# Attention by token tile: the second tile's scores, output and norm between the first tile's expert picks, on one Trainium2 core

## The chip, the cores and the metric

The kernel runs on one core of one Trainium2 chip. The number is device time in microseconds (us), of which three runs of the kernel before gave 1419.67, 1422.13 and 1423.77; their median is 1422.13.

## What is computed

256 tokens of width 1024, float32, go through two blocks (cut to what the change touches):

```python
# first block
x = x + rwkv7_time_mix(rms_norm(x, norm_a), ...)
k, v = shared_kv(x)                      # RMS norm, product, head norm and rotary on k
q, gate = rms_norm(x, norm_b) @ w_in_b   # 16 heads of 64; head norm and rotary on q
p = softmax(where(kpos <= qpos, q @ k.T / 8, NEG))   # one block of 256 keys: plain causal attention
x = x + ((p @ v) * silu(gate)) @ w_out_b
# second block, 16 meta tokens in front: recurrent branch and attention on n1 @ w_in, then experts
n1 = rmsnorm(h, norm1_g)
h = h + (sigmoid(g_rnn) * y_rnn + sigmoid(g_att) * y_att) @ w_out
# experts, for each token: 8 heads x 16 picks out of 16384 rows
coef = softmax(ts) * gelu(u[idx] . x2)
h = h + sum(coef * v[idx])
out = rmsnorm(h, final_g)[16:]
```

A token of the first tile (tokens 0 to 127) never looks at a key of the second tile.

## The kernel before

Four stages write one program: `time_mix`, `moba` (the first attention), `second_mix` (both branches of the second block) and `experts`. The tokens are two tiles of 128. Weights come from one packed tensor through a ring of eight slots of 512 KB; SyncE (the SP queue) issues them in the order of use, each when the panel eight places ahead of it in that order has been used. A matrix panel is eight 128x128 matmuls per tile.

`moba` handles both tiles together: keys, queries, values (`vb`, two halves of four loads), then a loop over eight pairs of heads. In a pair TensorE makes the scores of both tiles (lines 1518 and 1520), two parts of the gate product (1505), transposes the probabilities of the pair before (1527) and weighs the values (1543). VectorE masks and divides (1725 to 1744), ScalarE does exponentials and the gate's sigmoid. Then come the output panels of the first tile (`first_out`, 1557), those of the second (`project_out`, 1591), and beside these additions, squares and the norm of the first tile (1602 to 1802).

`second_mix` has a first pass for tile 0, written out whole, and a second pass for tile 1, which is a generator on each engine. `experts` puts these generators between its picks. A pick is one indirect gather on GpSimd: for each of 128 partitions a row of 2048 numbers (u and v side by side), 1 MB in all, into one of several places (`seat`). VectorE multiplies u with the token (3193), ScalarE makes the coefficient and a diagonal matrix (3034 to 3050), TensorE adds coefficient times v into two banks, a pair of picks at a time (2915), and gives the place free (`used`). 256 picks: 128 for the first tile's tokens, then 128 for the second's. `advance(i)` runs the generator of an engine before pick i: TensorE is ahead of the pick by 3, has a credit of `RATE` weight panels per pick, and starts at `START`, seven picks before the first. A generator that yields a name and a lag goes on only that many picks after TensorE made the named thing. Places: six from the start, a seventh (where the recurrent gate's weights were) from pick `GATED`, the rest from pick `LATER`. The end of the second pass must lie well before pick 128.

## Time and profile before

| | |
|---|---|
| median of three runs | 1422.13 us |
| profiled execution, its own time | 1427.83 us |
| its span, first to last instruction | 1426.0 us |
| PE, DVE, ACT busy in the span | 1188.5, 886.7, 508.4 us |
| moved by DMA | 414.93 MB, of these 269.50 MB gathers |

Engines are PE (TensorE), DVE (VectorE), ACT (ScalarE), POOL (GpSimd) and SP (SyncE). Of 40 equal slices of the span the profile gives the busy share of PE and of the DMA engines in tenths, and the rate:

```profile
PE   7999998999999999999897878986666665656564
DMA  8344100243324586779999999999999999999995
GB/s 314 129 150 148 47 3 3 76 158 122 119 89 131 196 301 214 238 266 399 365 421 413 394 393 379 421 420 423 413 425 425 423 426 424 424 425 426 425 425 245
```

Slice 19 begins at 642 us, about where the gathers begin. Left of it PE is full and the DMA engines are not; right of it it is the other way round.

### The profile page before, as it was taken

Reading aid. Unit: us, or ns where it says so; the run is one execution under the profiler, and the core shown is the slowest. Engines: PE = TensorE matmul, PEld = TensorE weight load, DVE = VectorE, ACT = ScalarE, POOL = GpSimd, SP = SyncE. Lnnn points to the kernel's source line nnn. Section 1 sums busy time; section 2 is a strip of 40 time slices with the busy share of each in tenths; the row PEclk is TensorE's granted clock in tenths of the full one; section 3 lists DMA queues with packets and bytes.
Section 4 is the critical chain, followed back from the end, with each engine's and each line's share of the span. In section 5 each row is a group of like instructions: output and inputs, shape, how many; then the busy total and the mean of one; then the engine's idle time right before and its main releaser. Section 6 shows DMA issues by size and latency. Waiting matters only on the chain.

```text
span 1426.0 us, 23109 instructions
## 1 busy us (share of the span) xinstructions
PE 1188.5 (83%) x8702; PEld 795.0 (56%) x8702; DVE 886.7 (62%) x2284; ACT 508.4 (36%) x1526; POOL 287.5 (20%) x269
## 2 busy tenths in 40 slices
PE   7999998999999999999897878986666665656564
PEld 4445798987479988998675544754122222222111
DVE  7526766556563563147585487566777787777654
ACT  1214222211262143122442476324344444344334
POOL 0000000000000000001231334322354344443440
PEclk9899999999999999999998989998678778787867
DMA  8344100243324586779999999999999999999995
GB/s 314 129 150 148 47 3 3 76 158 122 119 89 131 196 301 214 238 266 399 365 421 413 394 393 379 421 420 423 413 425 425 423 426 424 424 425 426 425 425 245
DMA packets 82960, 414.93 MB, mean 291 GB/s; under 512 B 10847, under 2 KB 15327, under 8 KB 49761
## 3 DMA queue, kind: packets, MB, share of 16 engines
q0 software_dynamic: 37152, 269.50, 45.6%
q1 hardware_dynamic: 45554, 143.69, 28.4%
q8 instruction: 70, 1.15, 0.3%
q14 instruction: 40, 0.33, 0.1%
q10 hardware_dynamic: 144, 0.26, 0.0%
HBM read 412.36 MB, written 1.06 MB: 290 GB/s over the span
## 4 chain that ended last, share of the span: by engine, by line
PE 46%; DMA 30%; DVE 6%; issue 3%; ACT 3%; POOL 2%; POOLq 0%; DVEq 0%; ACTq 0%
DMA row<-peer_in,arena 14%; PE bank L1893 12%; DMA arena<-peer_in,arena 12%; PE bank L2915 7%; DMA ring<-stream_in 4%; PE bank L1425 3%; PE bank L1505 2%; PE bank L2803 2%; PE bank L1482 2%; PE bank L846 2%; PE bank L2081 2%; PE bank L655 1%; PE bank L645 1%; POOL arena L3235 1%; DVE arena L3193 1%
## 5 line engine op out<-in xcount | busy, mean ns | idle before, releaser
L2915 PE MATMUL bank<-arena 128*64 128x512 f32 x808 | 321.6, 765 | 153.1 <-ACT arena L3050 153.1
L3193 DVE CUSTOM_DVE_ANT_0 arena<-arena 128x1024 f32<-128x1024 f32 x202 | 246.6, 1224 | 153.7 <-DMA arena<-peer_in,arena 150.8
L3235 POOL DMA_INDIRECT arena<-peer_in,arena x202 | 219.7, 1088 | 561.3 <-PE bank L2915 371.2
L2915 PEld LDWEIGHTS bank<-arena 128*64 128x64 f32 x808 | 76.5, 160 | 323.1 <-issue 319.7
L1893 PE MATMUL bank<-arena,ring 128*128 128x128 f32 (+1 forms) x1984 | 239.8, 281 | 13.3 <-DMA ring<-stream_in 11.7
L1893 PEld LDWEIGHTS bank<-arena,ring 128*128 128x128 f32 x1984 | 232.2, 194 | 27.6 <-issue 14.5
L3034 ACT ACTIVATE arena<-arena 128x2 f32<-128x2 f32 (+1 forms) x130 | 26.4, 203 | 393.6 <-DVE arena L3193 393.5
L3038 ACT ACTIVATE arena<-arena 128x1 f32<-128x1 f32 x256 | 85.4, 380 | 4.3
L3043 ACT ACTIVATE arena<-arena 128x1 f32<-128x1 f32 x256 | 84.1, 375 | 6.8 <-DVE arena L3199 6.4
L2803 PEld LDWEIGHTS bank<-arena,ring 128*128 128x128 f32 x512 | 65.8, 209 | 34.6 <-issue 29.3
L2915 PE MATMUL bank<-row,arena 128*64 128x512 f32 x112 | 71.5, 774 | 7.1 <-ACT arena L3050 7.1
L3050 ACT ACTIVATE arena<-cst,arena 128x64 f32<-128x64 f32 x256 | 75.9, 334 | 0.2
L2803 PE MATMUL bank<-arena,ring 128*128 128x128 f32 x512 | 71.6, 298 | 3.0 <-DVE arena L2556 3.0
L2665 POOL COPY arena<-wide 64x1152 f32<-64x1152 f32 x2 | 2.3, 1142 | 354.6 <-DVE wide L2419 354.5
L2915 PE MATMUL bank<-cst,arena 128*64 128x512 f32 x104 | 60.6, 713 | 0.6 <-ACT arena L3050 0.6
L496 PE MATMUL bank<-ring,arena 128*128 128x512 f32 x128 | 57.6, 613 | 0.0
L3193 DVE CUSTOM_DVE_ANT_0 row<-row,arena 128x1024 f32<-128x1024 f32 x28 | 34.3, 1225 | 26.5 <-DMA row<-peer_in,arena 26.4
L1425 PE MATMUL bank<-arena,ring 128*128 128x256 f32 x224 | 49.5, 379 | 0.0
L1425 PEld LDWEIGHTS bank<-arena,ring 128*128 128x128 f32 x224 | 42.5, 190 | 8.3 <-issue 2.9
L3193 DVE CUSTOM_DVE_ANT_0 cst<-cst,arena 128x1024 f32<-128x1024 f32 x26 | 31.8, 1224 | 23.0 <-DMA cst<-peer_in,arena 22.9
L1691 DVE RECIPROCAL arena<-arena 128x512 f32<-128x512 f32 x8 | 26.8, 3353 | 29.8 <-ACT arena L1619 29.8
L496 PEld LDWEIGHTS bank<-ring,arena 128*128 128x128 f32 x128 | 25.4, 198 | 32.8 <-issue 32.8
(395 smaller groups left out, 1856.6 us busy)
## 6 DMA issues: line engine op xcount, KB each, us to landing
ring<-stream_in SPq DMA_DIRECT2D x243, 512.0 KB, 4.7
ring<-stream_in SPq DMA_DIRECT2D x16, 384.0 KB, 5.6
arena<-peer_in,arena POOLq DMA_INDIRECT x202, 19.9
row<-rows_in SPq DMA_DIRECT2D x4, 512.0 KB, 18.2
ring<-stream_in SPq DMA_DIRECT2D x16, 128.0 KB, 7.4
cst<-cst_in SPq DMA_DIRECT2D x1, 1900.0 KB, 17.0
row<-rows_in POOLq DMA_DIRECT2D x2, 512.0 KB, 6.0
cst<-rg_w_in SPq DMA_DIRECT2D x1, 1024.0 KB, 6.7
```

Source lines behind the costliest of these rows:

```text
L496: mm = nc.tensor.matmul(banks[t][:, :], mix[name][:, k, t * P:(t + 1) * P], slot[:, i * 512:(i + 1) * 512], start=k == 0, stop=k == KT - 1)
L846: mm = nc.tensor.matmul(bank, slot[:, k * P:(k + 1) * P], kT[:, k, t * P:(t + 1) * P], start=k == 0, stop=k == KT - 1)
L1425: mm = nc.tensor.matmul(bank[:, (m % 2) * T:(m % 2 + 1) * T], slot[:, k * P:(k + 1) * P], src[:, k, :], start=k == 0, stop=k == KT - 1)
L1482: mm = nc.tensor.matmul(banks[t][:, :], xn["kb"][:, k, t * P:(t + 1) * P], slot[:, i * 512:(i + 1) * 512], start=k == 0, stop=k == KT - 1)
L1893: mm = nc.tensor.matmul(bank[:, at:at + width], slot[:, first + k * cols:first + (k + 1) * cols], src[:, k, :], start=k == 0, stop=k == kt ...
L2803: mm = nc.tensor.matmul(bank[:, i * P:(i + 1) * P], slot[:, k * P:(k + 1) * P], n2[t][:, k, :], start=k == 0, stop=k == KT - 1)
L2915: return nc.tensor.matmul(core.banks[2 * t + b][rows_of(j), :], diag[i % ND], places[seat[i]][:, D + b * 512:D + (b + 1) * 512], start=Fal ...
L3038: nc.scalar.activation(act_out[:, i:i + 1], act_out[:, i:i + 1], ACT.Tanh, bias=steep, scale=steep).then_inc(*activated.up())
L3043: nc.scalar.activation(act_out[:, i:i + 1], act_out[:, i:i + 1], ACT.Identity, bias=share, scale=share).then_inc(*coef_ready.up())
L3050: nc.scalar.activation(diag[i % ND], cst("halves"), ACT.Copy, scale=act_out[:, i:i + 1])\
L3193: ins = nc.vector.tensor_tensor_reduce(out=row, in0=row, in1=X2[t][i % 2], scale=STEEP, scalar=0.0, op0=ALU.mult, op1=ALU.add, accum_out=d ...
L3235: pool.indirect_dma_start(out=places[seat[i]], out_offset=None, in_=g.names["peer"], in_offset=bass.IndirectOffsetOnAxis(ap=index[:, i:i + ...
```

## The change

The first attention is cut by tile. In `moba` the loop over pairs now makes scores, probabilities and output for tile 0 alone; tile 1's second half of values comes after the output panels of tile 0 (its four loads are read again). The keys, queries and gate of tile 1 and the values of tile 0 are written to a tensor in DRAM (`spill`, four DMAs of 512 KB on the POOL queue) and brought back later to other places of the arena. A new generator, `late_pass`, does the rest of tile 1: 25 steps of scores, mask, exponential, division, transposition and weighing, then eight output panels (their weights read again), residual, and its norm. It stands in front of the second pass, so between the picks of tile 0.

The first norm of tile 0 keeps its chain, without the second tile's panels beside it. In `experts`: `RATE` 1.2 becomes 2.0; a seventh place is there from the start, the one of the recurrent gate's weights, dropped at pick 40, when SP loads these weights again after waiting for the last pick that used it; it comes back at pick 64 instead of 16; `LATER` 112 becomes 116; the routing of the second tile's first unit is put off to the last three pairs of unit 6.

```diff
         for half in range(2):
-            banks = [claim(pe, ("vb", t, half)) for t in range(TT)]
+            ts = range(TT - half)
+            for t in ts:
+                claim(pe, ("vb", t, half))
             for kp in range(KT // 2):
...
         def scores(j):
-            banks = [claim(pe, ("s_b", 2 * j + p), p) for p in range(2)]
...
+            for p in range(2):
+                key = ("s_b", 2 * j + p)
+                bank = claim(pe, key, p)
+                rows = slice(p * HD, (p + 1) * HD)
+                nc.tensor.matmul(bank[:, 0:P], rotated["qb"][rows, 0, j, :], rotated["kb"][rows, 0, j, :], start=True, stop=True).then_inc(*full(key))
...
+        rest_of_values((0, 1))
+        pe.wait_ge(g.summed_c.handle, 1)
+        bank = claim(pe, ("ss_c", 0))
+        nc.tensor.matmul(bank[:, 0:NM + P], cst("ones"), g.squares_c[:, 0, :], start=True, stop=True).then_inc(*full(("ss_c", 0)))
+        rest_of_values((2, 3))
...
+        def late_pass():
+
+            pe.wait_ge(brought.handle, 64)
+            copied(pe, ("vb", 1, 1))
+            for i in range(H + 9):
+                if i < H:
+                    late_scores(i)
+                if 5 <= i < H + 5:
+                    late_turn(i - 5)
+                if i >= 9 and i % 2:
+                    late_weigh((i - 9) // 2)
+                g.at["late", i] = g.now
+                yield ("late", i), 1
+            for n in range(2):
+                copied(pe, ("o_b1", n))
+            for m in range(KT):
+                late_out(m)
+                yield 1.0
+            yield ("out_b", 1, 1), 4
+            pe.wait_ge(squared_late.handle, 2)
...
-        for m in range(KT):
-            key = ("out_b", 1, m)
             bank = claim(pe, key)
-            project_out(bank[:, 0:P], m, 1).then_inc(*full(key))
...
+        kept = [(rotated["kb"][:, 1, :, :], rotated_up, 4), (rotated["qb"][:, 1, :, :], rotated_up, 8)]
+        for n, (src, signal, count) in enumerate(kept):
+            pool.wait_ge(signal.handle, count)
+            pool.dma_start(tiles(g.spill[n], P), src).then_inc(*spilled.dma())
+        for half in range(2):
+            copied(pool, ("vb", 0, half))
+        pool.dma_start(g.spill[2], V[0]).then_inc(*spilled.dma())
+        copied(pool, ("gateb", "pair", 3))
+        pool.dma_start(tiles(g.spill[3], P), tiles(gate, T)[:, :, P:T]).then_inc(*spilled.dma())
+
+    def bring(pool):
+
+        pool.wait_ge(spilled.handle, 64)
+        pool.wait_ge(g.rnn_ready[0].handle, 1)
+        pool.dma_start(late(0, D), g.spill[0]).then_inc(*brought.dma())
+        pool.dma_start(late(D, D), g.spill[2]).then_inc(*brought.dma())
+        filled(pool, ("att", 3, 0))
+        pool.dma_start(late(2 * D, D), g.spill[1]).then_inc(*brought.dma())
+        pool.dma_start(late(3 * D, D), g.spill[3]).then_inc(*brought.dma())
...
-    START, RATE = -7, 1.2
+    START, RATE = -7, 2.0
+    LATE_ROUTE = 5
...
-    GATED, LATER = 16, 112
+    DROPPED, GATED, LATER = 40, 64, 116
...
+            yield from g.late["pe"]
             yield from g.later["pe"]
...
+                steps = 5 if n == 0 else 3
+                if n == HP - 2:
+                    steps = 0 if q < LATE_ROUTE else 8
...
+        core.load_weights(sp, g.stream, core.slot_no["again", ("gr", 0)])
+        sp.wait_ge(used.handle, gates_wait)
+        g.load_gates(sp)
         core.load_weights(sp, g.stream, len(core.slots))
```

The order on PE, in the loop over pairs of heads of the first attention, one pair in the middle; before: scores of both tiles, gate, transposes, gate, weighing.

```order
L1518 MATMUL bank<-arena 128x128 x2
L1520 MATMUL bank<-arena 128x256 x2
L1505 MATMUL bank<-arena,ring 128x256 x4
L1527 MATMUL bank<-cst,arena 128x128 x6
L1505 MATMUL bank<-arena,ring 128x256 x4
L1543 MATMUL bank<-arena 64x256 x2
L1543 MATMUL bank<-arena 64x128 x2
```

Now, the same pair (1541 scores, 1527 gate, 1548 transposes, 1560 weighing):

```order
L1541 MATMUL bank<-arena 128x128 x2
L1527 MATMUL bank<-arena,ring 128x256 x4
L1548 MATMUL bank<-cst,arena 128x128 x2
L1527 MATMUL bank<-arena,ring 128x256 x4
L1560 MATMUL bank<-arena 64x128 x2
```

The second tile's scores, two thirds of the transposes and two thirds of the weighed columns are gone; both gate parts stay whole.

The order on PE from the last routing product before the first pick to the first weighed pair (2915). Before: mixer panels of the second pass (1893 and 1915) and the two matmuls that start the sum (2846).

```order
L2816 MATMUL bank<-arena 128x128 x2
L1893 MATMUL bank<-arena,ring 128x128 x64
L1915 MATMUL bank<-arena,ring 128x128 x8
L1893 MATMUL bank<-arena,ring 128x128 x24
L2846 MATMUL bank<-arena,cst 128x512 x2
L1893 MATMUL bank<-arena,ring 128x128 x24
L2915 MATMUL bank<-arena 64x512 x8
```

Now, from the same product on (1635 late scores, 1643 transposes, 1655 weighing, 3005 the sum's start, 3075 the weighed pair):

```order
L2975 MATMUL bank<-arena 128x128 x2
L1635 MATMUL bank<-arena 128x128 x12
L1643 MATMUL bank<-cst,arena 128x128 x2
...
L1655 MATMUL bank<-arena 64x128 x4
L3005 MATMUL bank<-arena,cst 128x512 x2
L1635 MATMUL bank<-arena 128x128 x2
L1643 MATMUL bank<-cst,arena 128x128 x2
L1635 MATMUL bank<-arena 128x128 x2
L1643 MATMUL bank<-cst,arena 128x128 x2
L1655 MATMUL bank<-arena 64x128 x4
L3075 MATMUL bank<-arena 64x512 x4
```

Fifteen weight panels stood before the first pair; now twelve steps of the late attention do, with no weights; the first late output panel stands before pick 14, and the first panel of the second pass before pick 26. From there four panels stand in most pairs, where two or three did.

The order on SP, from the load of the keys on. Before:

```order
L3241 DMA arena<-keys_in 128x256
L3242 DMA row<-rows_in 128x1024
L371 DMA ring<-stream_in 128x1024 x49
```

Now:

```order
L3408 DMA arena<-keys_in 128x256
L3409 DMA row<-rows_in 128x1024
L371 DMA ring<-stream_in 128x1024 x34
L2820 DMA cst<-rg_w_in 128x2048
L371 DMA ring<-stream_in 128x1024 x25
```

The second load of the gate weights stands in the row of the ring; it waits for the 35th use, and the 87 later weight loads are behind it.

## Rows read from the trace of the kernel before

**Rows 1.** Windows: stretch, length, busy us of PE, PEld, DVE, ACT, POOL, clock, DMA share, GB/s.

```profile
386.00:434.00 48.00, 48.00 (x306) 37.08 (x304) 30.58 (x142) 29.76 (x84) 0.00 (x0) 1.00 0.29 91
...
570.00:610.00 40.00, 39.36 (x350) 38.22 (x349) 6.37 (x22) 3.63 (x14) 0.00 (x0) 1.00 0.72 241
...
641.00:674.00 33.00, 29.49 (x246) 28.02 (x247) 24.78 (x85) 8.95 (x25) 5.74 (x6) 1.00 1.00 399
674.00:710.00 36.00, 30.40 (x200) 22.87 (x199) 22.16 (x65) 15.77 (x46) 9.38 (x10) 0.91 0.93 376
...
830.00:873.00 43.00, 36.44 (x223) 20.84 (x225) 35.64 (x119) 37.77 (x143) 18.72 (x16) 0.96 0.96 367
...
1200.00:1300.00 100.00, 63.72 (x253) 25.12 (x251) 77.33 (x208) 40.95 (x152) 43.86 (x40) 0.83 1.01 425
```

**Rows 2.** Timeline, first gather of the picks: start, us, engine, line, operation, idle before.

```profile
641.19 1.01 POOL L3235 DMA_INDIRECT arena<-peer_in,arena  x1 [159.20 <-DVE arena L3117]
```

**Rows 3.** Chain of waits through attention and output: start us, us, what.

```profile
361.54 3.43 PE bank L1482 x8
...
385.57 0.42 PE bank L1518 x4
...
394.32 0.42 PE bank L1518 x4
394.74 0.43 PE bank L1520 x4
395.18 1.92 PE bank L1505 x8
397.10 0.65 PE bank L1527 x6
397.75 1.73 PE bank L1505 x8
399.48 0.80 PE bank L1543 x8
...
432.69 1.34 PE bank L1557 x12
...
447.98 8.93 PE bank L1591 x80
...
467.14 17.30 PE bank L1893 x144
...
1417.59 1.96 PE bank L2915 x8
```

**Rows 4.** Timeline of the first tile's norm, 448 to 464 us.

```profile
448.01 0.69 DVE L1783 TENSOR_TENSOR res<-res,bank 128x512 f32<-128x512 f32 x1 [6.46 <-PE bank L1557]
...
450.74 0.31 DVE L1788 TENSOR_TENSOR arena<-arena 128x144 f32<-128x144 f32 x1
...
459.70 1.28 ACT L1671 ACT_TABLE_LOAD   x1
...
463.60 1.23 PE L1915 MATMUL bank<-arena,ring 128*128 128x128 f32 x8 [1.08 <-DVE arena L1776]
```

**Rows 5.** Timeline of DVE in one softmax of the first attention.

```profile
396.17 0.42 DVE L1725 CUSTOM_DVE_ANT_0 arena<-bank,cst 128x256 f32<-128x256 f32 x1
...
398.24 0.15 DVE L1741 RECIPROCAL small<-small 128x2 f32<-128x2 f32 x1
398.43 0.55 DVE L1744 TENSOR_SCALAR arena<-arena,small 128x128 f32<-128x128 f32 x2
```

**Rows 6.** DMA: packets, MB and share of a queue; issues, KB each, us to landing.

```profile
q0 software_dynamic: 37152, 269.50, 45.6%
...
ring<-stream_in SPq DMA_DIRECT2D x243, 512.0 KB, 4.7
...
cst<-rg_w_in SPq DMA_DIRECT2D x1, 1024.0 KB, 6.7
```

**Rows 7.** Chain of waits: the last gather's landing.

```profile
1393.72 20.96 DMA arena<-peer_in,arena
```

More of the change, by code:

```diff
@@ L1582, in _ @@
-        copied(pe, ("o_b", 3))
+                gate_part(next(parts))
+            if 1 <= i <= H // 2:
+                turn(i - 1)
+            if i < H // 2:
+                gate_part(next(parts))
+            elif i == H // 2:
+                copied(pe, ("o_b", 0))
+                for m in range(2):
+                    first_out(m, range(4))
+            if i == 2:
+                copied(pe, ("vb", 0, 0))
+                copied(pe, ("vb", 0, 1))
+            if i >= 2:
+                weigh(i - 2)
@@ new lines, in _, with late_scores @@
+        rest_of_values((0, 1))
[3 more added lines that the diff above has]
+        rest_of_values((2, 3))
+        def late_scores(h):
+            key = ("s_b1", h)
+            bank = claim(pe, key, 4 + h % 2)
+            rows = slice(h % 2 * HD, (h % 2 + 1) * HD)
+            for kt in range(TT):
+                mm = nc.tensor.matmul(bank[:, kt * P:(kt + 1) * P], Q_LATE[rows, h // 2, :], K_LATE[kt][rows, h // 2, :], start=True, stop=True)
+            mm.then_inc(*full(key))
@@ new lines, in late_out @@
+        def late_out(m):
+            key = ("out_b", 1, m // 4)
+            source = ("again", ("out_b", m))
+            if m % 4 == 0:
+                claim(pe, key)
+            bank = core.banks[core.bank_at[key][0]]
+            slot = core.weights(pe, source)
+            for k in range(KT):
+                mm = nc.tensor.matmul(bank[:, m % 4 * P:(m % 4 + 1) * P], slot[:, k * P:(k + 1) * P], OT_LATE[:, k, :],
+                                      start=k == 0, stop=k == KT - 1)
+            if m % 4 == 3:
+                mm.then_inc(*full(key))
+                core.used_by(source, key)
+                g.at[key] = g.now
+            else:
+                mm.then_inc(*core.used_now(source))
@@ new lines, in late_pass @@
+        def late_pass():
[17 more added lines that the diff above has]
+            pe.wait_ge(squared_late.handle, 2)
+            key = ("ss_c", 1)
+            bank = claim(pe, key)
+            for m in range(KT):
+                mm = nc.tensor.matmul(bank[:, 0:P], cst("ones"), SQ_LATE[:, m, :], start=m == 0, stop=m == KT - 1)
+            mm.then_inc(*full(key))
+            g.at[key] = g.now
+            yield key, 4
@@ new lines, in late_pass @@
+        def late_pass():
+            dve.wait_ge(brought.handle, 64)
+            for i in range(H + 9):
+                yield ("late", i), 1
+                if 1 <= i < H + 1:
+                    mask(i - 1, 1)
+                if 3 <= i < H + 3:
+                    divide(i - 3, 1)
+                if i == 17:
+                    late_gated(0)
+            late_gated(1)
+            for quad in range(2):
+                key = ("out_b", 1, quad)
+                yield key, 2
+                bank = filled(dve, key)
+                at = x[:, 4 * quad:4 * quad + 4, P:T]
+                nc.vector.tensor_tensor(at, at, tiles(bank[:, :], P), ALU.add).then_inc(*free(key))
+            yield ("ss_c", 1), 3
+            copied(dve, ("ss_c", 1))
+            lk(nc.vector.reciprocal(g.rstd_c[:, first:S], g.rstd_c[:, first:S]))
+            for j in range(KT):
+                nc.vector.scalar_tensor_tensor(out=g.second_in[1][:, j, :], in0=x[:, j, P:T], scalar=vec("norm1", j),
+                                               in1=g.rstd_c[:, first:S], op0=ALU.mult, op1=ALU.mult).then_inc(*g.normed_c.up())
@@ L3000, in front @@
         def front():
+            yield from g.late["act"]
             yield from g.later["act"]
@@ L3166, in front @@
         def front():
+            yield from g.late["dve"]
             yield from g.later["dve"]
```

401 lines of the change are left out of this document (216 added, 185 removed).

## The prediction, made before the changed kernel had run

> **What bounds the kernel now.** I read the windows first. In the pick stretch 1200 to 1300 us the DMA engines are full (share 1.01) at 425 GB/s, while PE is busy for 63.72 us, DVE for 77.33 us and GpSimd issues only 40 gathers in 100 us [rows 1]: 2.5 us per pick, which is the 1.05 MB of a gather (269.50 MB for 256 [rows 6]) divided by that rate. No engine is the bound there; bytes are. At the other end, from 386 to 434 us, in the first attention, the DMA share is 0.29 and PE is busy 48.00 of 48.00 us [rows 1]; the mixer of the first tile is alike (39.36 of 40 us, 241 GB/s) [rows 1]. So the program has two halves: a head that TensorE bounds, which ends with the first gather at 641.19 us [rows 2], and a pick phase that the DMA engines bound. Work that leaves the head makes the first gather earlier one for one. Bytes that enter the pick phase cost their time at 425 GB/s, and compute that enters it costs nothing as long as it leaves the DMA engines something to do. They are not quite full everywhere: 399 GB/s in 641 to 674, 376 in 674 to 710, and 367 in 830 to 873, where the attention steps of the second mixer's second tile stand between the picks [rows 1]. Against 425 that is 2.0, 4.1 and 5.9 us of empty DMA time (length times the missing share).
>
> Then the chain of waits through the head, to see what each removed piece occupies on PE [rows 3], the timeline of the norm between attention and mixer [rows 4] and of one softmax on DVE [rows 5].
>
> **The head: what is removed.**
> Values. One load of the wide value weights gives both tiles 3.43 us on PE [rows 3]. In the second half the second tile now comes only after the output panels, so four loads lose half each: 4 x 1.715 = 6.9 us. The rotations that stand between these loads have their DVE work done in gaps, and only the first is needed by the first scores.
> Attention stage. It runs from 385.57 to 432.69, 47.1 us. A pair of heads costs 0.42 + 0.43 (scores) + 1.92 + 1.73 (two gate parts) + 0.65 (six transposes) + 0.80 (weighing) = 5.95 us [rows 3]. Of this 0.43 of the scores goes, two of six transposes stay (0.22), and one third of the weighed columns (0.27): 0.42 + 3.65 + 0.22 + 0.27 = 4.56 us. The stage becomes 4.07 (no turn, no weighing yet) + 4.29 + 6 x 4.56 + 0.22 = 35.9 us, 11.2 less. The pair is now so short that ScalarE shows: a gate's sigmoid stands between exponentials every second pair, with a table load of 1.28 us on each side (the size is in [rows 4]), and I put 0.8 us of stall at each of four. That leaves 8.2 us.
> Output and norm. From the first out-panels' end at 447.98 to the mixer's second panel at 467.14 are 19.2 us [rows 3]; in them PE makes the second tile's panels while DVE mixes two tiles' additions and squares. Now only the first tile's chain is there: addition to the tree's end is 448.01 to 451.05, 3.0 us; PE is at two value loads meanwhile (half of 2 x 3.43 = 3.4 us), so the ones matmul stands at 3.4 us and takes 0.4; table load to first mixer matmul is 459.70 to 463.60, 3.9 us [rows 4]. That is 7.7 us. The norms then pace the first panel: 3.5 us before, with the second tile's additions and sum between (0.9 us), so 2.6 us. 10.3 us instead of 19.2: 8.9 less. The other two value loads (3.4 us) fit beside square root and reciprocal. The output panels of the first tile keep their 64 matmuls.
> Sum: 6.9 + 8.2 + 8.9 = 24.0 us. The first gather should be issued near 617 us.
>
> **The head: what is added.** Four spills of 0.5 MB go out while the DMA share is 0.29 [rows 1]: nothing; the waits for them at the mixer's start are for transfers issued some 15 us earlier. Four value slots are loaded a second time (2.1 MB), in a stretch where PE leaves 10 us between. The copies are brought back (2.1 MB), two when the recurrent part is done, two late in the output panels; at 241 GB/s in 570 to 610 [rows 1] there is room for 2.1 MB in 11 us. I cost all at nothing; if the ring of eight slots does not cover them it is up to 5 us (2.1 MB at 425 GB/s). GpSimd issues these in front of the gathers; its queue is otherwise idle there.
>
> **The pick phase: bytes.** The eight output panels are loaded again, 512 KB each, and the gate weights once more, 1024 KB [rows 6]: 4.19 + 1.05 = 5.24 MB, at 425 GB/s 12.3 us. Nothing can hide it where the engines are full, except the empty time named above.
> The Trainium skill, DMA: Bandwidth & Descriptors, Specifications, gives about 358 GB/s as what the memory can feed one core. By that the same bytes would be 14.6 us. The trace disagrees: 425 GB/s is held for 100 us [rows 1], and the sum goes by the trace.
>
> **The pick phase: empty DMA time.** The first tile now starts with 7 places instead of 6, and 25 steps of the late attention run one per pick; 12 stand on PE before it touches the first pair, where before fifteen weight panels stood. A step costs DVE a masking of 0.42 us, a reciprocal of 0.15, a scaling (two thirds of 0.55) and small operations and gaps, 1.25 us in all [rows 5]. A pick costs it 77.33/40 = 1.93 us with its share of routing [rows 1], and 0.25 more in the first unit, where routing goes faster: 3.4 us against 2.47 us of DMA per gather. Over 12 picks that is 11 us, less three weight slots that load meanwhile (1.6 MB, 3.7 us): 7.5 us. The same stretch had 2.0 + 4.1 us of it before, so 1.5 us is added. Bounds: -3 (the seventh place and a sooner first pair refill the queue better) and +8 (the 3.4 us hold for all 20 picks and the ring hides none).
> SyncE now stands still before it reloads the gate weights, until pick 34 is weighed; behind it are all weights of the ring from the gate panels on. The eight slots in front last PE through the pairs of picks 30 and 32, with nothing refilled: about 22 us to the end of pair 34, of which six gathers and two late slots fill 17.5. I take 4 us of empty time (0 if the ring lags, since then it has loads outstanding; 8 if it was full). PE then waits for 1.5 MB, but with the DMA engines full, which costs nothing more.
> The second mixer's attention moves from picks 34 to 56 to picks 56 to 80, again with 7 places, since the place of the gate weights comes back at gather 64: its 5.9 us stay. The panels run at up to 2.0 per pick instead of 1.2; the last query routing of the first tile is squeezed into three pairs: 0.5 us. Together +6 us, bounds -2 and +16.
>
> **The sum.** -24.0 + 12.3 + 6.0 = -5.7 us. The profiled execution took 1427.83 us, 5.7 above the median of the runs, 1422.13. Profiled I expect 1422.1, and as a median 1416.4 us.
>
> **Rivals.**
> A, the forecast: the head gives more than bytes and gaps take. 1416.
> B, slower: PE sets the pace of the panels. Where four panels stand in a pair, PE needs 1.96 us for the pair [rows 3] and 4 x 1.79 us (8.93 for five panels [rows 3]) = 9.1 us; DMA needs 4.94 for two gathers and 4.94 for 2.1 MB of panels, 9.9 us. Before, it was at most three panels, 7.3 us against 8.6. It decides from 0.8 us of waiting per pair on, or from a granted clock of 0.91 instead of 1.00, which is what 674 to 710 shows [rows 1]. At 1 us in each of 14 such pairs: 1430. Against it: 410 to 420 GB/s is usual where panels are plenty, and idle PE there is waiting for panels, not for clock.
> C, the head gives less: the ring delays the mixer by the 5 us above, and the chain scores, mask, exponential, division holds the pair at 5 us, which takes 4 more. Head 15 us, so 1425, no change. For it: DVE is busy 30.58 and ScalarE 29.76 of 48 us there before [rows 1], and ScalarE's gate work does not shrink. Against it: every row of the pair in the chain is PE's [rows 3].
> D, faster: the gaps do not grow, because the seventh place and prefetched output panels keep the queue full: -24 + 12.3 - 2: 1408. Against it is the load of DVE.
> That the change would not do what it says is excluded for the head by the order of the instructions; for the picks it only half does it, with half of the late steps in front of the first pair.
>
> **Numbers.** A 0.45, B 0.20, C 0.20, D 0.15. A's own range is 1410 to 1421. About 0.3% (4.3 us) is what a measurement of this kernel can tell from no change, so faster means under 1417.9. A lies under it with 0.40 of its 0.45, D wholly: faster 0.55. No change: 0.05 of A, 0.15 of C, 0.02 of B, 0.22. Slower: 0.05 of C, 0.18 of B, 0.23. The range for 8 of 10 goes from D's centre less its uncertainty, 1405, to B's, 1431.
>
> **What would show it.** Right: first gather at 614 to 620 us; pair of heads at 4.5 to 5 us on PE with scores, one turn pair and weighing alone; panels' end to mixer's second panel 10 to 11 us; from first gather to last landing 15 to 22 us longer than before, where it is 1393.72 + 20.96 - 641.19 = 773.5 us [rows 2, 7]. A dip of the DMA rate to 330 to 370 GB/s over the 30 us after PE's first weighed pair, and one of a few us shortly before the second load of the gate weights. B would show as PE busy above nine tenths, GpSimd waiting on PE, and under 400 GB/s around picks 26 to 54. C would show as PE waiting on DVE or on the ring before 617 us. The forecast is wrong if the head shortens by less than 18 us or the pick phase grows by more than 24.

## The result, and the profile after

The changed kernel takes 1446.47 us (median of 4 runs, 1443.91 to 1449.80), the kernel before in the same session 1421.33 (4 runs, 1419.67 to 1423.77): ratio 1.0177, interval 1.0149 to 1.0205. It is slower by 25 us where 5.7 less was forecast; the forecast had the wrong sign, and the time lies 15 us above its range.

The profiled execution of the changed kernel took 1443.91 us (span 1442.1). One thing must be known before two traces are laid side by side. In a stretch whose instructions are the same in both kernels, before's profiled execution ran for a while at the lower clock: from 50 to 61 us the granted clock was 0.51 there and PE got through 15 matmul instructions, in the changed one's it was 1.00 and 27. (From 40 to 50 us it was 0.86 in the one and 1.00 in the other.) Windows of before, and of after:

```profile
50.00:61.00 11.00, 11.00 (x15) 4.36 (x14) 5.14 (x6) 2.39 (x4) 0.00 (x0) 0.51 0.00 0
```

```profile
50.00:61.00 11.00, 11.00 (x27) 4.95 (x26) 9.46 (x8) 1.56 (x3) 0.00 (x0) 1.00 0.27 87
```

From there on the same work stands 7.84 us later in before's trace: value weights are used at 361.54 there [rows 3], at 353.70 after (below). All comparisons of points in time take off these 7.84 us.

**The head is 28.2 us shorter.** The chain of waits of after, values to the second block's mixer (start us, us, what):

```profile
345.12 6.87 PE bank L1493 x16
...
353.70 3.43 PE bank L1493 x8
...
370.87 0.42 PE bank L1541 x4
...
388.56 0.42 PE bank L1541 x4
388.98 1.93 PE bank L1527 x8
390.90 0.22 PE bank L1548 x2
391.12 1.73 PE bank L1527 x8
392.85 0.37 PE bank L1560 x4
...
407.58 1.79 PE bank L1573 x16
...
422.65 3.44 PE bank L1493 x8
...
431.55 17.30 PE bank L2053 x144
```

A pair of heads is 0.42 + 1.93 + 0.22 + 1.73 + 0.37 = 4.67 us, all of them PE's, and no pair is longer. The attention stage, from the first scores to the first output panel, is 407.58 - 370.87 = 36.7 us against 47.1 [rows 3]. From the first out panels' end to the mixer's second panel are 431.55 - 422.65 = 8.9 us against 19.2. The first gather is issued at 605.17, where before it was 641.19 - 7.84 = 633.35 [rows 2].

**The pick phase is 52.9 us longer.** The end of the chain in after:

```profile
1409.35 22.19 DMA arena<-peer_in,arena
```

From the first gather to this landing are 1431.54 - 605.17 = 826.4 us, before 773.5 [rows 2, 7]. So -28.2 + 52.9 = +24.7 us. The loss lies in the first 112 of 256 gathers. The issue of a gather (the first is number 0), in us after the first:

| gather | 7 | 16 | 32 | 48 | 64 | 80 | 112 | 255 |
|---|---|---|---|---|---|---|---|---|
| before | 37 | 70 | 127 | 197 | 244 | 294 | 400 | 753 |
| after | 29 | 58 | 119 | 212 | 286 | 338 | 453 | 804 |

The changed kernel is ahead up to gather 32 and falls back from 40 on: 42 us behind at 64, 53 at 112. From 112 on both take 351 to 353 us. That it is ahead at first is no gain: the weights that before loaded in this time come later here. The DMA engines say it more sharply. Windows of after (length, busy us of PE, PEld, DVE, ACT, POOL, clock, DMA share, GB/s):

```profile
605.00:620.00 15.00, 11.02 (x48) 8.19 (x48) 13.87 (x63) 9.08 (x29) 6.67 (x7) 0.66 0.98 387
620.00:640.00 20.00, 17.34 (x88) 9.88 (x89) 17.09 (x63) 9.12 (x33) 2.87 (x4) 0.75 0.49 188
640.00:665.00 25.00, 16.80 (x106) 9.00 (x105) 16.45 (x56) 9.81 (x36) 8.16 (x7) 0.86 0.74 281
...
680.00:700.00 20.00, 18.87 (x132) 15.89 (x133) 9.27 (x26) 4.75 (x17) 3.53 (x4) 0.88 0.76 276
750.00:770.00 20.00, 16.09 (x116) 11.76 (x115) 15.75 (x53) 6.83 (x24) 5.06 (x5) 1.00 0.78 296
828.00:862.00 34.00, 24.75 (x173) 21.36 (x174) 18.79 (x54) 8.41 (x26) 5.02 (x4) 0.85 0.66 247
1200.00:1300.00 100.00, 64.08 (x248) 25.39 (x248) 79.62 (x224) 40.32 (x149) 42.80 (x40) 0.83 1.01 425
```

Length times the share missing to 425 GB/s gives the empty DMA time: 11.2 us in 620 to 640, 8.5 in 640 to 665, 7.0 in 680 to 700, 6.1 in 750 to 770, 14.2 in 828 to 862. Over the whole pick phase, from the first gather's issue to the last one's landing, it is 66.1 us against 25.5 before, 40.6 more (to about 1 us, since the rates are whole numbers). The whole phase of after, and of before:

```profile
605.17:1431.54 826.37, 594.34 (x3238) 341.77 (x3238) 560.84 (x1590) 345.86 (x1180) 275.09 (x256) 0.85 0.96 391
```

```profile
641.19:1414.68 773.49, 567.84 (x2932) 310.01 (x2934) 540.65 (x1497) 328.95 (x1129) 282.11 (x256) 0.84 1.00 411
```

In the five windows PE is busy for 0.87, 0.67, 0.94, 0.80 and 0.73 of the time, and DVE for 0.85 in the first of them, so no one engine is full in all. The window from 1200 to 1300 is as before [rows 1]: where nothing stands between the picks, the two kernels are alike.

What empties them is seen at GpSimd, which issues the gathers. Timeline of POOL, after:

```profile
634.31 0.94 POOL L3402 DMA_INDIRECT arena<-peer_in,arena  x1 [20.64 <-PE bank L3075]
...
658.24 1.68 POOL L3402 DMA_INDIRECT cst<-peer_in,arena  x1 [10.77 <-PE bank L3075]
```

All seven places are taken at 612.73, the eighth gather waits 20.64 us for PE's first pair, and others wait 10.77 us at 658 and 13.74 us at 689. But a long wait for a place is not enough to empty the DMA engines. Before, with six places, the seventh gather waited 28.16 us for PE's first pair, and the rate from 641 to 674 us was still 399 GB/s [rows 1]. The difference is what else was there to move. POOL's timeline of before, and SyncE's queue in that wait:

```profile
676.61 0.94 POOL L3235 DMA_INDIRECT arena<-peer_in,arena  x1 [28.16 <-PE bank L2915]
```

```profile
644.71 30.13 SPq L371 DMA_DIRECT2D ring<-stream_in  x15
```

PE went through weight panels there, so the ring emptied and fifteen loads went out. In after PE goes through late steps, which use no weights; the ring is full, and SyncE issues three loads in 37.6 us:

```profile
603.17 37.61 SPq L371 DMA_DIRECT2D ring<-stream_in  x3
```

What holds PE back before the wait at 658 is in the chain of waits, after:

```profile
638.70 8.07 DMA arena<-peer_in,arena
646.80 1.25 DVE arena L3358 x2
...
653.07 0.61 DVE arena L1913
...
653.81 1.12 PE bank L1655 x8
...
661.46 10.12 DMA arena<-peer_in,arena
```

PE's late weighing (L1655) claims a bank that DVE's gate product (L1913) empties, and stands still for 7.6 us until 653.81. In DVE's order that product stands behind a product of a pick (L3358), which waits until 646.80 for a gather to land, and then behind DVE's own work: that product, routing, a mask, a second product of a pick and a scaling, from 646.80 to 653.07. So about 1 us of PE's stand is the landing and the rest DVE's busy time. The pairs behind PE's stand wait too, and with them the places that the next gathers need. It is a ring of waits: landing, DVE, PE, place, gather. The waits of PE from 605 to 761 us, after (line, for whom, us in total, times, longest):

```profile
PE bank L1670 <- DVE arena L1913: 8.7, 1, 8.7
...
PE bank L1655 <- DVE arena L1913: 7.6, 1, 7.6
PE bank L1635 <- DVE small L1863: 5.9, 3, 3.8
```

Before the first pair (632.33 us) no landing is in the chain. DVE waits for 0.2 us in all from 605 to 634 us; the chain runs through its routing and masks up to 622.27 us and then through PE, which has no idle time from 624.50 to 634.31 us. Before the last of the five windows the landings weigh more. DVE stands 5.92 us for one, with the second mixer's recurrence (L2644) behind it, and PE stands 10.22 us for that. Timelines of DVE and PE, after:

```profile
826.33 1.23 DVE L3358 CUSTOM_DVE_ANT_0 arena<-arena 128x1024 f32<-128x1024 f32 x1 [5.92 <-DMA arena<-peer_in,arena]
```

```profile
833.09 6.36 PE L2053 MATMUL bank<-arena,ring 128*128 128x128 f32 x32 [10.22 <-DVE arena L2644]
```

SyncE's queue from 735 to 770 us, and then PE's timeline:

```profile
SPq L2820 <- PE bank L3075: 20.4, 1, 20.4
```

```profile
775.70 3.54 PE L2053 MATMUL bank<-arena,ring 128*128 128x128 f32 x15 [9.60 <-DMA ring<-stream_in]
```

SyncE stands 20.4 us before the second load of the gate weights; PE has used up the ring and waits 9.6 us for the first weights behind it.

The page's list of issues, after, has 255 ring loads of 512 KB where before had 243 [rows 6], the gates' weights twice, and 4.2 MB of copies out and back.

### The profile page after: what moved, and what is told of

It is laid out like the page before. It is cut to its first block, busy times and chain, and to the rows that moved or that the text cites. A ratio compares the mean times of both kernels' runs of the same rounds, so it can differ in the third digit from the quotient of the medians.

```text
span 1442.1 us, 23325 instructions
## 1 busy us (share of the span) xinstructions
PE 1180.6 (82%) x8780; PEld 802.2 (56%) x8780; DVE 885.7 (61%) x2303; ACT 514.5 (36%) x1537; POOL 285.1 (20%) x277
## 4 chain that ended last, share of the span: by engine, by line
PE 48%; DMA 26%; DVE 10%; issue 3%; ACT 2%; POOL 1%; POOLq 0%; SPq 0%; DVEq 0%; ACTq 0%
DMA arena<-peer_in,arena 22%; PE bank L2053 15%; PE bank L3075 7%; PE bank L1440 3%; DVE arena L3358 3%; PE bank L1527 2%; PE bank L1493 2%; PE bank L846 2%; DMA ring<-stream_in 2%; PE bank L645 1%; PE bank L655 1%; PE bank L2236 1%; POOL arena L3402 1%; PE bank L1670 1%; DMA row<-peer_in,arena 1%
## 5 line engine op out<-in xcount | busy, mean ns | idle before, releaser
L3075 PE MATMUL bank<-arena 128*64 128x512 f32 x816 | 296.0, 735 | 135.0 <-ACT arena L3211 135.0
L3358 DVE CUSTOM_DVE_ANT_0 arena<-arena 128x1024 f32<-128x1024 f32 x204 | 248.9, 1225 | 178.3 <-DMA arena<-peer_in,arena 176.4
L3402 POOL DMA_INDIRECT arena<-peer_in,arena x204 | 216.8, 1063 | 424.4 <-PE bank L3075 356.1
L2053 PE MATMUL bank<-arena,ring 128*128 128x128 f32 (+1 forms) x1984 | 237.5, 281 | 25.7 <-DMA ring<-stream_in 13.8
L2053 PEld LDWEIGHTS bank<-arena,ring 128*128 128x128 f32 x1984 | 231.8, 195 | 37.2 <-issue 20.4
L3075 PEld LDWEIGHTS bank<-arena 128*64 128x64 f32 x816 | 72.6, 157 | 269.8 <-issue 266.8
L3075 PE MATMUL bank<-row,arena 128*64 128x512 f32 x112 | 66.3, 724 | 28.7 <-ACT arena L3211 28.7
L2962 PE MATMUL bank<-arena,ring 128*128 128x128 f32 x512 | 68.4, 291 | 0.0
L3075 PE MATMUL bank<-cst,arena 128*64 128x512 f32 x96 | 57.1, 727 | 0.8 <-ACT arena L3211 0.8
L3358 DVE CUSTOM_DVE_ANT_0 row<-row,arena 128x1024 f32<-128x1024 f32 x28 | 34.3, 1224 | 36.3 <-DMA row<-peer_in,arena 35.9
L3402 POOL DMA_INDIRECT row<-peer_in,arena x28 | 29.2, 1044 | 103.2 <-PE bank L3075 100.7
L3075 PEld LDWEIGHTS bank<-row,arena 128*64 128x64 f32 x112 | 15.0, 153 | 54.7 <-issue 53.9
```

Source lines behind the costliest of these rows:

```text
L2053: mm = nc.tensor.matmul(bank[:, at:at + width], slot[:, first + k * cols:first + (k + 1) * cols], src[:, k, :], start=k == 0, stop=k == kt ...
L2962: mm = nc.tensor.matmul(bank[:, i * P:(i + 1) * P], slot[:, k * P:(k + 1) * P], n2[t][:, k, :], start=k == 0, stop=k == KT - 1)
L3075: return nc.tensor.matmul(core.banks[2 * t + b][rows_of(j), :], diag[i % ND], places[seat[i]][:, D + b * 512:D + (b + 1) * 512], start=Fal ...
L3358: ins = nc.vector.tensor_tensor_reduce(out=row, in0=row, in1=X2[t][i % 2], scale=STEEP, scalar=0.0, op0=ALU.mult, op1=ALU.add, accum_out=d ...
L3402: pool.indirect_dma_start(out=places[seat[i]], out_offset=None, in_=g.names["peer"], in_offset=bass.IndirectOffsetOnAxis(ap=index[:, i:i + ...
```

## The experiments

Each was run beside the kernel before, and its ratio is to that kernel; differences "to the changed kernel" are between medians, of which one alone is uncertain by about 4 us. W and P in the expectations are two theories: W, mine after the result, that waits leave the DMA engines empty; P, rival B of the prediction, that PE with four panels in a pair sets the pace. The prediction's own theory, that bytes set the pick phase, is called the bytes theory. (W in e1 counts 38.6 us of empty time; the windows above give 40.6.) The table behind c4 has the gathers' issue times of the versions that matter most.

**e1, no seventh place at the start.** Six places until pick 64, the gates' weights stay and are loaded once.

```diff
-        order, uses, latest = list(range(len(free_now) + 1)), ...
+        order, uses, latest = list(range(len(free_now))), ...
...
-        sp.wait_ge(used.handle, gates_wait)
-        g.load_gates(sp)
```

> The changed kernel without the seventh place at the start: the gate weights are loaded once and stay until gather 64. Theory W (the pick phase grew by 51 us: 12.3 for bytes, 38.6 for DMA time left empty, of it 19.5 around the late attention, 6 where SyncE stands before the second load of the gate weights, 14 where PE stands for the recurrent branch with six places): 1.05 MB less is 2.5 us, the stand of SyncE goes, 6 us, and the late attention has six places instead of seven, which costs 1 to 5 us: 1439 to 1444. Rival P (PE, with four panels in a pair, sets the pace, and the waits only show it): the panels are the same, so only the bytes count, 1444.

Measured: 1453.41 us (1450.72 to 1459.81), ratio 1.0239 [1.0196, 1.0283]: 7 us more than with the seventh place, though 1.05 MB less are loaded (2.5 us) and SyncE doesn't stand. Both theories had said it would be faster. Gathers 16 and 32 are issued at 67 and 142 us instead of 58 and 119. The seventh place is worth more than it costs, a first sign that bytes alone don't set the pace here.

**e3, the gates' place back at pick 48** instead of 64.

```diff
-    DROPPED, GATED, LATER = 40, 64, 116
+    DROPPED, GATED, LATER = 40, 48, 116
```

> The changed kernel with the place of the gate weights back from gather 48 instead of 64, so seven places stand while PE waits for the recurrent branch. W: one more gather is in flight and VectorE is not held up by a landing before it does the recurrence: 5 to 10 of the 14 us go, 1437 to 1442. P: nothing, 1446.

Measured: 1440.48 us (1440.21 to 1443.35), ratio 1.0143 [1.0109, 1.0178], 6.0 less, as W had it and P had not. The window that answers to after's 828 to 862 has 330 GB/s instead of 247:

```profile
828.00:863.00 35.00, 27.79 (x184) 21.85 (x184) 21.48 (x60) 13.09 (x37) 5.46 (x4) 0.85 0.86 330
```

**e4, the reload four slots later** in the row of the ring.

```diff
-        core.load_weights(sp, g.stream, core.slot_no["again", ("gr", 0)])
+        core.load_weights(sp, g.stream, core.slot_no["again", ("gr", 4)])
```

> The changed kernel with the second load of the gate weights four slots later in the order of the ring, so the 35th use is over when SyncE comes to it. W: the 6 us of empty DMA time before the load go, and PE's stand for the ring after it too: 1440. P: 1446, since DMA and PE do the same work.

Measured: 1438.02 us (1436.09 to 1443.09), ratio 1.0115 [1.0081, 1.0149], 8.5 less; W had said 1440 and P 1446. SyncE's wait halves, and the window of that place is nearly full. Waits of SyncE's queue from 700 to 780 us, and the window, of e4:

```profile
SPq L2820 <- PE bank L3075: 10.7, 1, 10.7
```

```profile
749.00:769.00 20.00, 20.00 (x154) 15.85 (x153) 15.55 (x51) 6.14 (x22) 6.03 (x5) 1.00 0.99 394
```

**c2, both of these.**

> Both repairs of the rows at once: the place of the gate weights is back from gather 48, and they are loaded again four slots later. Theory W (waits): the gains are of different places and add up, 6 and 8 us: 1432 (1429 to 1436). Rival: they are one gap, since a place more only moves PE's stand; then 1438 as with the later load alone.

Measured: 1437.37 us (1435.3 to 1439.78), ratio 1.0115 [1.0084, 1.0147], 9.1 less and not the 14.5 of the sum: W's number is missed, and the rival's, 1438, is met. Its reason, one gap counted twice, does not show in the traces: in c2 both stretches are better filled, 408 GB/s in 749 to 769 us (297 in the changed kernel) and 314 in 828 to 863. With an error of some 4 us in each difference, the 5.4 us between 9.1 and 14.5 may be noise.

**e8, the late steps empty**, on ACT and DVE as on PE. The panels, the norm, all loads and the pace of one step per pick stay.

```diff
             for i in range(H + 9):
-                if i < H:
-                    late_scores(i)
-                if 5 <= i < H + 5:
-                    late_turn(i - 5)
-                if i >= 9 and i % 2:
-                    late_weigh((i - 9) // 2)
+                if i in (15, 23):
...
                 yield ("late", i), 1
```

> The changed kernel with the 25 late steps empty: scores, masks, exponentials, division, transposes and weighing of the second tile are left out (one matmul stands in for each half of its output); the pace, all loads, the late output panels and the norm stay. W: the 19.5 us go down to 5, since what is left is that no weights are loaded there: 1431. P: PE, DVE and ACT of the steps (50 us of work between 17 picks) were not the limit, panels are: 1442 or more.

Measured: 1431.16 us (1428.75 to 1433.06), ratio 1.0070 [1.0046, 1.0093]: the steps cost 15.3 us, as W had it; P is refuted for them. The eighth gather (number 7) is issued 17 us after the first instead of 29, and the first two gaps are gone. SyncE issues no more weight loads there than in the changed kernel: gathers alone fill the time when PE comes early enough. The gap at the recurrence, before the second attention, stays (second row). The rate is 400 GB/s in 620 to 640 us and 404 in 640 to 665. Windows of e8:

```profile
620.00:640.00 20.00, 11.92 (x48) 4.27 (x44) 14.68 (x38) 6.92 (x26) 8.67 (x8) 0.76 1.00 400
795.00:830.00 35.00, 23.45 (x160) 18.76 (x159) 18.96 (x48) 16.55 (x36) 6.60 (x6) 0.80 0.74 289
```

**e7, the late steps without reciprocal and scaling** on DVE.

```diff
+            if t:
+                dve.sem_inc(*divided[t].up())
+                return
             part, row = den[t][:, h:h + 1], scored(h) if t else SC[:, h, :]
```

> The changed kernel with VectorE's reciprocal and division of the late probabilities left out (16 times 0.15 and 0.35 us). If VectorE's 3.4 us and more per pick hold the gathers of the late attention back, 0.6 us for each of 16 steps goes, 8 us: 1438. If it is the chain across the engines and PE at half clock, it gives 3 us or less: 1443 to 1446.

Measured: 1444.72 us (1443.59 to 1446.09), ratio 1.0173 [1.0144, 1.0202]: 1.8 less, within the error. In its trace gather 16 is issued 2.9 us sooner after the first and gather 64 2.6 us sooner, which later picks lose again (table below). DVE's scaling is 3 us of the price at most; its masks, routing and products were not varied.

**e10, the late steps at half the width**, in scores, mask, exponential, scaling, turn and weighing.

```diff
-            for kt in range(TT):
+            for kt in range(1, TT):
...
-            row, width = (scored(h), T) if t else ...
+            row, width = (scored(h)[:, P:T], P) if t else ...
```

> The changed kernel whose 25 late steps see only the second tile's own keys: scores 128 wide instead of 256, one transpose, half the weighing, mask, exponential, copy and scaling 128 wide. The first tile's keys are left out for the second tile's tokens. The number of steps and the waits between the engines stay. Without the steps the kernel gave back 15.3 us. If it is the work in the steps (busy time of PE, DVE and ACT) that paces the picks, half of it goes and about half the cost: 1438 to 1441. If it is the fixed part of each step, the chain from engine to engine and PE standing in front of the pairs, under 3 us: 1444 to 1447.

Measured: 1446.99 us (1444.53 to 1448.21), ratio 1.0173 [1.0148, 1.0198], no change. In its trace the first two gaps are 4 us smaller (228 and 318 GB/s in 620 to 640 and 640 to 665 us), gather 16 comes 4.0 us sooner and gather 64 2.6, and this is lost again by gather 112. So of the 17 us that e8 gains up to gather 16, half of the steps' width is worth 4. The rest goes with there being steps at all: their fixed parts on each engine and the order in which they wait for each other. Which of these, e8 and e10 do not tell.

**e9, seven of eight late output panels use the first one's weights**, so 3.67 MB are not loaded.

```diff
-            source = ("again", ("out_b", m))
+            source = ("again", ("out_b", 0))
...
-            else:
-                mm.then_inc(*core.used_now(source))
```

> The changed kernel with one loaded panel for all eight late output panels: seven loads of 512 KB are left out (the output is computed with wrong weights), PE's work is the same. Bytes theory: 3.67 MB at 425 GB/s, 8.6 us, so 1438. Rival (W taken to the end): the loads stand where the DMA engines are half empty, so most of them are free: 1443 to 1446.

Measured: 1448.26 us (1442.13 to 1451.16), ratio 1.0180 [1.0144, 1.0216]. At 425 GB/s these bytes are 8.6 us; leaving them out gives none of it, and gather 64 is issued 286.5 us after the first instead of 286.3. What is given back by the loads is lost as empty time: the rate over the stretch from 665 to 705 us falls from 350 to 272 GB/s, which is 0.078 MB/us x 40 us = 3.1 MB, nearly all that was left out. Windows of after, and of e9:

```profile
665.00:705.00 40.00, 28.89 (x188) 21.54 (x187) 24.47 (x73) 11.83 (x41) 9.32 (x10) 0.83 0.89 350
```

```profile
665.00:705.00 40.00, 27.67 (x195) 21.50 (x194) 24.25 (x72) 12.15 (x44) 10.10 (x10) 0.83 0.69 272
```

**b1, the kernel before with the panels closer** (`RATE` 2.0 instead of 1.2).

```diff
-    START, RATE = -7, 1.2
+    START, RATE = -7, 2.0
```

> The kernel before with up to 2.0 panels per pick instead of 1.2, nothing else. W: panels in closer order leave the DMA engines as full, since weights and gathers are one queue of bytes: 1421 plus or minus 3. Rival P: PE sets the pace of pairs with four panels: 1426 to 1434.

Measured: 1428.84 us (1428.36 to 1431.18), ratio 1.0061 [1.0037, 1.0085]: about 8 us slower, where W had said no change and P 5 to 13. PE's waits before weighing double. Waits of PE from 641 to 1041 us, of before and of b1:

```profile
PE bank L2915 <- ACT arena L3050: 23.5, 10, 4.6
```

```profile
PE bank L2915 <- ACT arena L3050: 49.2, 19, 6.8
```

Rival B of the prediction lives on closer panels. For the kernel before it is confirmed in kind, at 8 us where it had 14. Its mechanism, a full PE, holds in one of the two stretches where the rate dips: from 665 to 700 us PE has no idle time, from 700 to 740 it has. Windows of b1:

```profile
665.00:700.00 35.00, 35.00 (x274) 29.61 (x273) 21.76 (x56) 14.99 (x48) 5.62 (x6) 1.00 0.93 347
700.00:740.00 40.00, 31.60 (x218) 25.40 (x217) 28.30 (x75) 16.71 (x37) 6.64 (x8) 0.87 0.87 348
```

b1 also repeats what before showed of a long wait with panels: its seventh gather waits 37.02 us for PE, with six places, and the rate from 632.7 to 665 us is 401 GB/s.

**x1, no steps, place back at 48, reload later.** e8 and c2 together.

> The changed kernel with three edits at once: the 25 steps of the late attention are left empty on PE, DVE and ACT (their computation is left out; the panels, the norm and every load stay), the gates' place comes back at pick 48 instead of 64, and the weights reload four slots later in the ring's order. Alone, the first gave 1431.2 us and the other two together 1437.4, against 1446.5 for the changed kernel. Working theory: the steps and the missing place are separate gaps, so the gains add up: 1446.5 - 15.3 - 9.1 = 1422 (1419 to 1425), and the fill of DMA between 190 and 225 us after the first gather, where the run without steps lost 11.2 us, loses under 5. What is then left above the forecast of 1416 is the closer panels (rate 2.0), which cost 8 in the kernel before. Rival: the gaps are coupled, what one gives the next takes: 1427 to 1431.

Measured: 1418.30 us (1412.2 to 1421.73), ratio 0.9972 [0.9955, 0.9989], 28.2 less than the changed kernel, 3.8 more than the sum of the two alone, which is within the error. This bare kernel takes about what was forecast for the whole one. The first two gaps of the changed kernel are down to 2.6 and 0.2 us.

**c3, c2 and three picks of lag before the first late output panel**, so that PE goes on with pairs while ACT and DVE finish the late attention.

```diff
+            yield ("late", H + 8), 3
             for n in range(2):
                 copied(pe, ("o_b1", n))
-    LATE_ROUTE = 5
+    LATE_ROUTE = 6
```

> The changed kernel with the gates' place back at pick 48, the weights reloaded four slots later, and PE three picks late at the first late output panel, so that it doesn't stand in front of the pairs waiting for ACT's copy and DVE's gate product of the late attention (the last query routing moves one unit of steps with it). Without the third edit it gave 1437.4. If the waits of PE at the late output panels (13.8 us for the ring, 8.7 for DVE's gate product) hold up the pairs behind them, 1432 to 1434. If these panels only wait for what the DMA engines would bring later anyway, 1436 to 1439.

Measured: 1435.75 us (1425.44 to 1437.49), ratio 1.0098 [1.0072, 1.0124], 1.6 less than c2: inconclusive, between the two expectations. Its eight times lie far apart, and the profiled execution (1427.59 us) is 8 us under their median.

**e11 and c4, DVE's gate product earlier.** e11 in the changed kernel, one step earlier; c4 in c3, two steps (15 where the lines below have 16).

```diff
-                if i == 17:
+                if i == 16:
                     late_gated(0)
```

> The changed kernel with one product on DVE moved: late_gated(0), which empties the bank that PE's late weighing claims again, stands in late step 16 instead of 17. PE waited 7.6 us there, at 646 us of the changed kernel, in front of all pairs behind it; the gap of DMA in that stretch (640 to 665 us) was 8.5 us. If PE standing in front of the pairs is what costs in the late steps, half or more of the 7.6 us comes back: 1439 to 1443 against 1446.5. If the pace there is set by the landings that DVE waits for anyway, the wait moves to the next step: 1445 to 1448.

> The combined kernel (place back at pick 48, weights reloaded four slots later, PE three picks late at the first late output panel; it gave 1435.8) with late_gated(0) in late step 15. If PE's wait in front of the late weighing (8.3 us there) costs: 1429 to 1433. If landings set the pace: 1434 to 1437.

Measured: e11 1445.03 us (1443.19 to 1446.81), ratio 1.0160 [1.0128, 1.0192], no change; c4 1430.42 us (1426.83 to 1434.42), ratio 1.0077 [1.0058, 1.0097], within the first of its two expectations. That is 5.3 less than c3 between medians, and 3 by the ratios; the ranges of the two overlap, so the gain is likely but not shown beyond noise. The waits of PE tell e11 and c4 apart. One step earlier PE's wait for the product is 6.4 us instead of 7.6. Two steps earlier this wait is in c4's list no more. The second gap shrinks: the rate there rises from 263 GB/s in c3 to 371 in c4. The first stays, at 227 and 206. The two profiled executions took nearly the same time in all (1427.59 and 1426.91 us), but c4's gathers 24 and 64 are 6 us sooner. Windows of c3, and of c4:

```profile
638.00:663.00 25.00, 16.75 (x103) 9.05 (x102) 16.20 (x56) 9.81 (x36) 7.12 (x7) 0.80 0.70 263
```

```profile
639.00:664.00 25.00, 20.50 (x134) 11.30 (x132) 22.31 (x74) 11.75 (x44) 11.72 (x10) 0.93 0.93 371
```

The issue of a gather, in us after the first (the first is number 0), in the profiled executions:

| gather | 7 | 16 | 24 | 64 | 112 | 255 |
|---|---|---|---|---|---|---|
| after | 29.1 | 57.5 | 94.1 | 286.3 | 453.2 | 804.2 |
| e7, no scaling | 27.6 | 54.6 | 91.3 | 283.7 | 456.4 | 807.5 |
| e8, steps empty | 16.8 | 40.6 | 77.2 | 267.7 | 440.5 | 791.2 |
| e9, one panel | 29.0 | 58.9 | 96.8 | 286.5 | 458.0 | 809.4 |
| e10, half width | 25.3 | 53.5 | 92.8 | 283.7 | 458.0 | 808.1 |
| c3 | 28.2 | 57.7 | 85.6 | 272.6 | 439.4 | 791.3 |
| c4 | 28.6 | 54.1 | 79.1 | 266.6 | 436.2 | 787.0 |

From gather 64 to 112, where the late steps are over, the changed kernel's profiled execution takes 167 us and those of e7, e9 and e10 171 to 174. So a few us up to gather 64 can be lost there without the edit having to do with it.

c4 computes all that the reference does and recovers 16 of the 25 us (14 by the ratios). No version that computes everything beats the kernel before.

## Why the prediction was wrong

**Head: right in kind, too small.** 24.0 us forecast, 28.2 measured. Values 6.9, measured 6.9 (from 345.12 to 370.87 are 25.7 us; before, from 345.12 + 7.84 to 385.57 [rows 3], 32.6). Attention 8.2 (four stalls of 0.8 off 11.2 would be 8.0), measured 10.4: the 3 us taken off for ScalarE's table loads were not there, and the 11.2 from PE's rows alone would have been 0.8 off. Output and norm 8.9, measured 10.3: the mixer's panel follows the second pair of value loads directly, and the table load stands beside them. Spills, second value loads and copies back cost nothing, as forecast. Rival C is refuted.

**The step that failed** is the first paragraph's: "Bytes that enter the pick phase cost their time at 425 GB/s, and compute that enters it costs nothing as long as it leaves the DMA engines something to do." That is true of 1200 to 1300 us, from which it was read, and untrue of the first 112 gathers. There seven places hold 7 x 2.5 = 17.5 us of DMA work. When PE stands longer than that before a pair, only weight loads can keep the DMA engines busy, and these go out only as PE uses panels. Before, PE used fifteen weight panels in its long stand; the late steps that took their place use none. The forecast saw the exchange ("where before fifteen weight panels stood") and priced it at 1.5 us. The terms:

- Bytes, 12.3 us. As bookkeeping it closes (12.3 + 40.6 of empty time = 52.9, the growth of the phase), but as a cause it does not hold for the larger part: e9 shows that 3.67 of the 5.24 MB are free, because they fill time that would be empty.
- Empty time, +6.0 us. Measured +40.6. The late attention was put at 1.5 us and costs 15.3 (e8). The sum had DVE's 3.4 us per pick against 2.47 of DMA. DVE does pace the time before the first pair, where it waits for 0.2 us in 29; but as a rate per pick this misses that PE frees no place until twelve steps are through, and after that stands behind single products in DVE's order: half the width gives 4 us at most (e10), no scaling 3 at most (e7), and moving one product by two places 5.3 between medians (c4). I had also let three weight loads fill the time before the first pair. In the trace the ring was already full when the gathers began: of the three loads in 37.6 us the first two go out by 605 us, and the third only at 640.45, behind the first gap.
- SyncE's standing, 4 us plus "again with 7 places, so its 5.9 us stay". Measured 9.1 us for both repairs (c2). The wait of 20.4 us was foreseen (22). The second attention keeps its loss roughly, 4.5 us in 905 to 955 (387 GB/s). But in front of it, at the recurrence, where six places are left between picks 40 and 64, 14.2 us are lost, and for that the prediction had no term.
- The closer panels, 0. In the kernel before they cost 8 us (b1). Rival B had them at 14, by a full PE, which b1 shows in one stretch of two. Of its signs, the changed kernel has GpSimd waiting on PE and rates under 400 GB/s, and PE above nine tenths in one of the five windows (18.87 of 20 us in 680 to 700).

With the head's 4.2 more, these make 1416.4 - 4.2 + 13.8 (15.3 less the 1.5 in the forecast) + 9.1 + 8 = 1443, where 9.1 stands beside the 4 already in the forecast, so some 1439 to 1443 against 1446.5. "Slower" had a chance of 0.23 in the forecast, by rival B at 1430. By its own last sign, a pick phase longer by more than 24 us, the forecast is wrong: it is 52.9. The sum is rough: the pieces are not additive (c2 less than its two parts, x1 more), and the price of `RATE` was measured in the kernel before only. What stays open is the first gap, some 9 to 11 us wide in every traced version with full steps and seven places: that it goes with the steps is shown (e8), and that DVE's routing and masks and then PE's work at the lower clock are the chain in front of it is seen in the trace; what each is worth is not measured, and no version kept weight panels among the late steps.

The rate of 358 GB/s in the Trainium skill, DMA: Bandwidth & Descriptors, Specifications, has no part in the miss; 425 GB/s is held for 100 us after the change too (last window).

## What to carry to other kernels

A phase that the DMA engines fill is bound by bytes only as long as there is something to move while the engine that frees the buffers stands. Multiply places by DMA time per piece (here 17.5 us), and compare that with every stretch of other work put in front of a freeing instruction. Where the stretch is longer, ask what else will be moved: here a stand of 28 us cost next to nothing while PE used weight panels (399 GB/s), and one of 21 us left the engines half empty when it used none (188 GB/s). Then look at where each result that the freeing engine waits for stands in the other engine's order: behind its other work, and behind waits for landings. An engine's mean share over 400 us, or a window where nothing is interleaved, says nothing of this; windows of 15 to 30 us do.

## What the hardware showed that was not expected

The granted clock falls to its lower level (1.2 of 2.4 GHz) at the start of the picks. From 605 to 610 us PE is busy for 2.19 of 5 us at a granted clock of 0.97, and from 610 the clock is 0.50. Window of after:

```profile
610.00:615.00 5.00, 5.00 (x21) 3.93 (x20) 4.63 (x21) 2.82 (x12) 2.81 (x3) 0.50 0.99 405
```

It is back at 1.00 from 630.66 on. Four late scores take 1.18 us at 629 and 0.71 us at 630.66. Timeline of PE, after:

```profile
629.19 1.18 PE L1635 MATMUL bank<-arena 64*128 64x128 f32 x4
...
630.66 0.71 PE L1635 MATMUL bank<-arena 64*128 64x128 f32 x4
```

So most of what stands before the first pair is done at half speed, which makes the pair later still; in e8 the clock is as low (0.76 in 620 to 640 us, as 0.75 here) and the gap is not there, so it isn't the cause alone. And two executions of the same instructions are 7.84 us apart behind the stretch around 50 us in which one had the lower clock (0.51 against 1.00 in 50 to 61): a point in time of one trace can be set against another's only after such an offset is taken off.
